# Hybrid decoder layer: the attention of a query block for all eight heads together, scores in two bank pairs

**Profiler page.** One profiled execution on the slowest core, in us unless ns is written; L12 is line 12 of the kernel. 1 busy time (PEld: TensorE's weight loads), 2 busy tenths in 40 slices (PEclk: granted clock), 3 DMA queues, 4 the chain that ended last, 5 costly groups with the idle time before them and its releaser, 6 DMA issues.

```text
span 2230.9 us, 29332 instructions
## 1 busy us (share of the span) xinstructions
PE 2198.6 (99%) x11957; PEld 1855.4 (83%) x11957; DVE 1154.4 (52%) x1997; ACT 826.8 (37%) x1328; POOL 153.1 (7%) x186
## 2 busy tenths in 40 slices
PE   7999999999999999999999999999999999999997
PEld 7878888888867888888877888888887799999997
DVE  5776535446376544534547454444546644444443
ACT  4773323243174322224338332223426532222223
POOL 1330000000041000000013000000003200000000
PEclk9999999999999999999999999999999999999999
DMA  7455224222634222222343422222254322222221
GB/s 270 155 190 179 92 87 151 95 95 76 226 114 170 95 95 95 90 99 88 139 172 111 170 95 96 94 94 95 86 180 149 116 100 82 94 87 81 91 87 67
DMA packets 78921, 264.77 MB, mean 119 GB/s; under 512 B 9521, under 2 KB 13825, under 8 KB 78772
## 3 DMA queue, kind: packets, MB, share of 16 engines
q1 hardware_dynamic: 73504, 246.58, 32.1%
q0 software_dynamic: 3232, 9.80, 1.3%
q10 hardware_dynamic: 2052, 6.53, 0.7%
HBM read 231.04 MB, written 32.84 MB: 118 GB/s over the span
## 4 chain that ended last, share of the span: by engine, by line
PE 92%; DVE 3%; ACT 2%; issue 1%; DMA 1%; POOL 1%; ACTq 0%; DVEq 0%; POOLq 0%
PE bank L724 29%; PE bank L726 29%; PE bank L725 29%; PE bank L886 1%; PE bank L855 1%; PE bank L868 1%; POOL s_p L611 1%; PE bank L896 1%; DMA out_y_p<-y_tok 1%; DVE s_p L1694 1%; PE bank L818 0%; ACT s_p L1293 0%; PE bank L765 0%; DMA xs_tok<-in_x_sample 0%; PE bank L749 0%
## 5 line engine op out<-in xcount | busy, mean ns | idle before, releaser
L724 PE MATMUL bank<-x_hi,w_hi 128*128 128x512 f32 (+1 forms) x2224 | 786.9, 354 | 4.6 <-DVE x_lo L1595 3.2
L726 PE MATMUL bank<-x_hi,w_lo 128*128 128x512 f32 (+1 forms) x2224 | 780.6, 351 | 0.0
L725 PE MATMUL bank<-x_lo,w_hi 128*128 128x512 f32 (+1 forms) x2224 | 779.1, 350 | 0.0
L1178 ACT ACTIVATE w_hi<-w_raw 128x1024 fp32r<-128x1024 f32 (+1 forms) x294 | 304.7, 1036 | 992.3 <-PE bank L726 961.2
L724 PEld LDWEIGHTS bank<-x_hi,w_hi 128*128 128x128 f32 x2224 | 419.1, 188 | 71.5 <-issue 11.7
L725 PEld LDWEIGHTS bank<-x_lo,w_hi 128*128 128x128 f32 x2224 | 419.4, 189 | 55.7 <-issue 1.0
L726 PEld LDWEIGHTS bank<-x_hi,w_lo 128*128 128x128 f32 x2224 | 418.8, 188 | 56.4
L724 PE MATMUL bank<-a_hi,w_hi 128*128 128x512 f32 (+1 forms) x1168 | 412.0, 353 | 2.8 <-DVE a_lo L1772 1.5
L1554 DVE TENSOR_TENSOR w_lo<-w_raw,w_hi 128x1024 fp32r<-128x1024 f32 (+1 forms) x294 | 351.4, 1195 | 122.0 <-ACT w_hi L1178 122.0
L726 PE MATMUL bank<-a_hi,w_lo 128*128 128x512 f32 (+1 forms) x1168 | 411.7, 352 | 0.0
L725 PE MATMUL bank<-a_lo,w_hi 128*128 128x512 f32 (+1 forms) x1168 | 410.9, 352 | 0.0
(11 more groups left out here) (308 smaller groups left out, 1603.1 us busy)
## 6 DMA issues: line engine op xcount, KB each, us to landing
w_raw<-in_units SPq DMA_DIRECT2D x222, 512.0 KB, 3.3
w_raw<-in_units SPq DMA_DIRECT2D x64, 448.0 KB, 3.1
w_hi<-keep SPq DMA_DIRECT2D x51, 512.0 KB, 3.3
w_lo<-keep SPq DMA_DIRECT2D x51, 512.0 KB, 4.4
w_kept<-keep SPq DMA_DIRECT2D x30, 512.0 KB, 4.2
keep<-w_hi SPq DMA_DIRECT2D x22, 512.0 KB, 5.1
keep<-w_lo SPq DMA_DIRECT2D x22, 512.0 KB, 6.1
x_tok<-in_x_prompt POOLq DMA_DIRECT2D x12, 512.0 KB, 5.5
```

What stands on the lines that cost most here:

```text
L724: nc.tensor.matmul(out, h, hi[:, kt, c0:c1], start=(first and kt == kts[0]), stop=False)
L725: nc.tensor.matmul(out, h, lo[:, kt, c0:c1], start=False, stop=False)
L726: mm = nc.tensor.matmul(out, l, hi[:, kt, c0:c1], start=False, stop=(kt == kt_of[u] - 1))
L1178: A(w_hi[:, slot(b, u), 0:n], w_raw[:, u % RAW, 0:n], ACT.Copy).then_inc(w_hi_ready, 1)
```

**Starting point.**

- median of 3 runs: 2234.45 us (2233.4 to 2234.64)
- the profiled execution, its own time: 2232.71 us
- its span: 2230.9 us
- mean granted TensorE clock: 0.997
- busy: PE, DVE, ACT, POOL: 2198.6, 1154.4, 826.8, 153.1 us
- the `mixers` stage: block 0, 1, 2, 3 begin at: 60.2, 608, 1143, 1678 us

**Task.**

```python
u = rmsnorm(x, g_mix)
z = u @ w_in + b_in                       # 2048 x 1024 by 1024 x 1792
q, k, v, xb, yb = split(z)
s = q @ k.T * 64**-0.5 - slope * dist     # 128 queries x 256 keys, per head
m = max(max(s), sink)
p = exp(s - m); p = p / (sum(p) + exp(sink - m))
attn = p @ v
xc = causal_conv(xb)                      # width 4
r, i = sigmoid(xc @ w_a), sigmoid(xc @ w_i)
a = exp(-8 * r * softplus(-lam)); b = sqrt(1 - a*a) * i * xc
h_t = a_t * h_(t-1) + b_t                 # the scan
mix = concat([attn, h * gelu(yb)])
h = x + mix @ w_out + b_out
y = h + (silu(gate) * up) @ w_ffn_out     # hidden 2816
```

**Patch.** Steps are issued by pairs, one query block at a time:

- The scores of even steps go to S and those of odd steps to TB (`banks_of`), so that both are issued in a row. All transposes go to S now, the gates to TB.
- PE's two `attend` of a query block also stand in a row; of one query block, they come after the scores of the next. `probs_T(s0)`, `gates(qb)` and `probs_T(s1)` stand apart from each other in the pair's second unit.
- The two transposes of a pair stand one and a quarter and one and three quarter units behind the pair's scores; before, each step's stood one and a half or one and three quarter units behind its own. The transposes of step 7 move ahead of the output projection.
- DVE's and ACT's orders are rewritten for a pair. ACT's `lru_gates` waits for a new signal `scanned` (the scan is over) in place of `lmix_f`, which waits at the square now. In query block 0, ACT copies the transposes of step 0 before it starts `exps(1)`.
- In block 0, DVE's two `w_lo` splits of a pair stand at the pair's end, after `probs_T(s1)`.

The count of matmuls, transposes, vector and scalar passes is unchanged. The diff, cut to its core:

```diff
+        def banks_of(s):
+            return TB if s % 2 else S
...
         def gate_banks(b, c):
-            return S if c else (V, G[(place_of(b, UH + 1, 0) + 2) % 3])
+            return TB if c else (V, G[(place_of(b, UH + 1, 0) + 2) % 3])
...
@@ PE, scores and probs_T
-                    elif s % 2 == 0 and s > 2:
-                        gates_read.wait(pe, b, s // 2)
+                    elif s == 1:
+                        read_in.wait(pe, b, UH)
+                        v_ready.wait(pe, b, 1)
+                    elif jp == 0:
+                        pTa_ready.wait(pe, b, s if qb > 1 else 1)
+                        pTb_ready.wait(pe, b, s if qb > 1 else 1)
+                    elif qb == 1:
+                        sc_read.wait(pe, b, 2)
                     else:
-                        sc_read.wait(pe, b, s)
+                        gates_read.wait(pe, b, qb)
...
@@ PE, the order
+                for qb in range(QB):
+                    s0, s1 = 2 * qb, 2 * qb + 1
+                    early = 2 if wide_at(b, UH + s0) else 0
+                    scores(s0)
+                    if qb == 0:
+                        unit(s0)
+                        scores(s1)
+                        unit(s1, 5 - early, lambda: gates(0), 6 - early, lambda: probs_T(0))
+                        continue
+                    scores(s1)
+                    if qb == 1:
+                        if wide_at(b, UH + s0):
+                            gates_read.wait(pe, b, 1)
+                        unit(s0, 4 - 2 * early, lambda: probs_T(1), 6 - early, lambda: attend(0), lambda: attend(1))
                     else:
...
+                        attend(s0 - 2)
+                        attend(s0 - 1)
+                        unit(s0)
+                    unit(s1, 2 - early, lambda: probs_T(s0), 5 - early, lambda: gates(qb), 6 - early, lambda: probs_T(s1))
...
@@ PE, into the output projection
                 part(0, recurrent[:2])
+                part(ahead[1][0], recurrent[:2], ahead[1][1])
                 attend(NUN - 2)
-                part(ahead[1][0], recurrent[:2], ahead[1][1])
-                probs_T(NUN - 1)
+                attend(NUN - 1)
                 part(ahead[2][0], recurrent[:2], ahead[2][1])
-                attend(NUN - 1)
...
@@ ACT, the order
+                for qb in range(QB):
+                    s0, s1 = 2 * qb, 2 * qb + 1
+                    exps(s0)
+                    if qb == 0:
+                        read_branch(s0)
+                        probs_T(s0)
+                        exps(s1)
...
+                        lru_gates(0)
+                        lru_decay(0)
+                        read_branch(s1)
+                        continue
+                    if qb == 1:
+                        probs_T(1)
+                        lru_root(0)
+                        exps(s1)
+                        attn_hi(0)
+                    else:
+                        attn_hi(qb - 1)
+                        exps(s1)
+                        lru_root(qb - 1)
+                    read_branch(s0)
+                    probs_T(s0)
+                    gelu_tanh(qb - 1)
+                    lru_gates(qb)
...
+                        probs_T(s1)
+                        lru_hi(qb - 1)
+                        lru_decay(qb)
+                    read_branch(s1)
...
@@ DVE, the order
+                for qb in range(QB):
+                    s0, s1 = 2 * qb, 2 * qb + 1
+                    softmax_1(s0)
+                    if qb == 0:
+                        softmax_2(s0)
+                        conv(0)
+                        conv_end(0)
+                        softmax_1(s1)
+                        probs_T(s0)
+                        softmax_2(s1)
+                        split(b, UH + s0 + RING)
+                        continue
+                    if qb == 1:
+                        lru_square(0)
+                        softmax_2(s0)
+                        probs_T(1)
+                        softmax_1(s1)
+                        conv(qb)
+                        conv_end(qb)
+                        softmax_2(s1)
+                    else:
+                        softmax_1(s1)
+                        softmax_2(s0)
+                        lru_square(qb - 1)
+                        conv(qb)
+                        softmax_2(s1)
+                        conv_end(qb)
+                    if qb == QB - 1:
+                        split(b, UH + s0 - 1 + RING)
+                    gelu_arg(qb - 1)
+                    lru_input(qb - 1)
+                    lru_scan(qb - 1)
+                    probs_T(s0)
+                    lru_mix(qb - 1)
+                    attn_lo(qb - 1)
+                    probs_T(s1)
+                    if qb < QB - 1:
+                        split(b, UH + s0 - 1 + RING)
+                    lru_lo(qb - 1)
+                    split(b, UH + s0 + RING)
```

More of the change, by code:

```diff
@@ L385, in hymba_layer @@
         lru_sqrt = Signal(sem("lru_sqrt"), LC)
+        scanned = Signal(sem("scanned"), LC)
         lmix_f = Signal(sem("lmix_f"), LC)
@@ L854, in scores @@
                         for jj in range(2):
-                            mm = nc.tensor.matmul(S[g][:, jj * 256:(jj + 1) * 256],
+                            mm = nc.tensor.matmul(banks_of(s)[g][:, jj * 256:(jj + 1) * 256],
                                                   qT[r, 2 * jp + jj, qb * P:(qb + 1) * P],
@@ L898, in gates, with unit @@
                     gates_done.by(mm)
-                for s in range(NUN):
-                    scores(s)
-                    if s >= 2:
-                        attend(s - 2)
+                def unit(s, *steps):
                     wide = wide_at(b, UH + s)
@@ L906, in mixers @@
                         gemm(b, wide, UH + s, x_hi, x_lo, None, None, 0)
[L907 to L921 removed]
+                    at = 0
+                    for step in (*steps, KT):
+                        if callable(step):
+                            step()
+                        elif step > at:
+                            gemm(b, wide, UH + s, x_hi, x_lo, None, list(range(at, step)), 1 if wide else None)
+                            at = step
+                for qb in range(QB):
[12 more added lines that the diff above has]
+                        unit(s0, 4 - 2 * early, lambda: probs_T(1), 6 - early, lambda: attend(0), lambda: attend(1))
+                    else:
+                        attend(s0 - 2)
+                        attend(s0 - 1)
+                        unit(s0)
+                    unit(s1, 2 - early, lambda: probs_T(s0), 5 - early, lambda: gates(qb), 6 - early, lambda: probs_T(s1))
                 def mix_ready(kt):
@@ L1299, in probs_T @@
                     av_done.wait(act, b, s - 1)
-                    pTa_ready.by(A(pT[:, s % 2, 0:4, :], TB[0][:, :].rearrange("p (n q) -> p n q", n=4), ACT.Copy))
+                    pTa_ready.by(A(pT[:, s % 2, 0:4, :], S[0][:, :].rearrange("p (n q) -> p n q", n=4), ACT.Copy))
                 def lru_gates(c):
                     gates_done.wait(act, b, c + 1)
-                    lmix_f.wait(act, b, c)
+                    scanned.wait(act, b, c)
                     src = gate_banks(b, c)
@@ L1315, in lru_decay @@
                         between()
+                    lmix_f.wait(act, b, c)
                     lru_exp.by(A(om[:, :], ra[:, :], ACT.Square))
@@ L1334, in attn_hi, with read_branch @@
                                  V[:, :].rearrange("p (c q) -> p c q", c=4), ACT.Copy))
-                for s in range(NUN):
-                    exps(s)
-                    if s >= 3 and s % 2 == 1:
-                        attn_hi((s - 3) // 2)
-                    if s == NUN - 1:
-                        lru_hi(LC - 2)
-                    if s % 2 == 1:
-                        if b == 0 and s == 1:
-                            act.wait_ge(setup_done, 3)
-                        lru_gates(s // 2)
+                def read_branch(s):
                     kind, c = ORDER[s]
                     u = UH + s
-                    if s >= 1:
-                        probs_T(s - 1)
                     if kind == "x":
@@ L1779, in attn_lo @@
                                      a_hi[:, 0:4, qb * P:(qb + 1) * P], ALU.subtract))
-                for s in range(NUN):
-                    softmax_1(s)
-                    if s >= 3 and s % 2 == 1:
-                        lru_input((s - 3) // 2)
-                        lru_scan((s - 3) // 2)
-                        lru_mix((s - 3) // 2)
-                        attn_lo((s - 3) // 2)
-                    if s >= 2 and s % 2 == 0:
-                        lru_square((s - 2) // 2)
-                        conv(s // 2)
-                    if s >= 4 and s % 2 == 0:
-                        lru_lo((s - 4) // 2)
-                    kind, c = ORDER[s]
-                    if s == 0:
-                        conv(0)
-                    softmax_2(s)
-                    if s >= 1:
-                        probs_T(s - 1)
```

(11 more changed lines are left out.)

57 lines of the change are left out of this document (20 added, 37 removed).

**Forecast.** PE, busy 99% of the span, was taken as the bound. Blocks 0 to 3 summed as 5.0 + 0.15 + 0.15 + 0.5 = +5.8 us on 2232.7: 2238.5, as median 2240.3; range 2234.0 to 2247.5.

**Outcome.** About level: a run takes 0.39% more time than it did.

The changed kernel takes 2242.82 us (median of 6 runs, 2241.45 to 2244.0), the kernel before beside it 2234.55 (2233.15 to 2235.41): the ratio is 1.0039, 95% interval 1.0029 to 1.0050. It is slower by 8.3 us where +5.8 was forecast, inside the range of 2234.0 to 2247.5. The profiled execution took 2242.26 us, its span is 2240.5.

What follows compares the result with a forecast made beforehand.

Steps and rivals of the forecast that it cites:

- PE's own work: On PE in each block: joining scores and products of two steps saves group starts, 1.5 us a block, 6 in four.
- Wait (a): Start of each block: PE's step 1 transposes wait for POOL, as ACT copies step 0's transposes before exps(1); 0.9 us.
- Wait (b): Start of each block: step 3's transposes wait for DVE's copy of step 2's, which stands behind the scan; 1.1 us.
- Wait (c): Start of each block: the next scores wait for the copies of step 3; 0.3 us.
- The first gates: PE's first gates of a block come 0.3 us earlier, since softmax_2 no longer stands between the convolution's halves.
- The steady pair: Later pairs of steps in blocks 1 to 3 last 18.7 us, with DVE and POOL delivering in time.
- the ring: Block 0: weight load, high split, exps, DVE's passes and low split close a circle of 21.1 us against PE's 19.7.
- Block 3's end: At block 3's output projection, what PE won waits for the recurrent chain of ACT and DVE; +0.5 us, 0 to +1.5.
- Rival 1: Loads are not late enough, so block 0 gives only +1.9 and the sum is +2.7: 2237.2; chance 0.24.
- Rival 2: Faster: PE's groups win 6 us, lateness at starts and in block 0 doesn't come, old waits go: 2225.8; chance 0.11.
- Rival 3: Slower by more: grouping saves nothing, +6, 2246.3, or table loads hold ACT again, +10, 2250.5; chance 0.09.
- rival 4: The order is changed and PE never notices, all its waits staying as they are: 2234.5; chance 0.04.

Runs made afterwards that it cites:

- e4: The changed kernel with ACT starting exps(1) ahead of its copy of step 0's transposes, as the kernel before did: 2236.04 us.
- e5: The changed kernel with DVE's copy of step 2's transposes ahead of the recurrent input and scan in the second pair: 2241.89 us.
- e6: The changed kernel with the edits of e1 and e4, and both DVE copies of transposes early in the second pair: 2233.30 us.
- e11: The changed kernel with e1's splits, e4's order, and DVE multiplying one of a step's four heads in blocks 1 to 3: 2228.67 us.
- e1: The changed kernel with DVE's first low split of a pair moved earlier than the pair's end in block 0: 2238.82 us.
- e2: The changed kernel with POOL multiplying only two of a step's four heads, so the output differs: 2239.76 us.
- e9: The changed kernel with two DVE passes (input product, last mix product) cut to one column, POOL's work whole, output differs: 2233.79 us, one run.

**Why the prediction was right, and which terms were off.**

- **PE's own work**: forecast -1.5 a block. Measured by the groups' costs: scores and products together 0.47 saved, twice (forecast 0.56); apart 2.23 + 2.08 against 4.58, 0.27 (0.36); the last products 2.08 against twice 1.21, 0.34 (0.35); gates alone cost 1.71 to 1.72, the 1.72 of the earlier trace rows, so nothing (0.3). Sum 1.55. The prediction's upper bound of 7.4 is 7.3 by its own terms. The groups were less good than taken, the gates better.
- **Wait (a)**, POOL ahead of step 1's transposes: forecast 0.9, measured 0.7 (the prediction's own terms for PE add up to 7.3 and not 7.2, so 0.8); its cause, the copy ahead of `exps(1)`, is shown by e4. In block 0 it was 1.4.
- **Wait (b)**, DVE's copy: forecast 1.1, measured 1.1 by the timeline, 1.3 by the group's cost. The sum of passes was right (its "six tiles" are paid, rightly, as four: 2.8 us); the remedy it suggests was not (e5, e6, e11), since POOL ends at the same time and DVE's chain as a whole is late.
- **Wait (c)**, the next scores: forecast 0.3, measured 0.1.
- **The first gates**: forecast 0.3 earlier; their wait was 0.3 longer instead in all three blocks (1.3, 0.8 and 0.6 became 1.6, 1.1 and 0.9). In blocks 2 and 3 this repeats (1.1 and 0.9 in e1, 1.0 and 1.1 in e5), in block 1 it lies within the scatter told above. `softmax_2` did leave the convolution. Yet the convolution lies beside POOL now and takes 3.8 us from its first copy to its last pass, where 3.54 stood with `softmax_2` in it, in each of the three blocks.
- **The steady pair**: forecast 18.7, "POOL's multiplications take 3.8 a step and have over 0.9 in hand. No new wait here." This step failed. POOL took 5.0 and 5.5 us a step, 10.5 in a row, and every later pair lasted 19.11: 0.43 x 2 = 0.86 us a block. With the gates' 0.6 and 0.2 of wait (b) that is 1.66; waits (a) and (c) took 0.4 of it back and PE's own work 0.05, which leaves the 1.2 that blocks 1 and 2 had over the forecast. The row taken was POOL's duration beside the work of the old order; the change moved what lies beside it. e2 gives the 18.7 back, and e9 shows that single DVE passes make the length.
- **Block 0**: forecast +5.0, measured +5.4, the ring to the digit (21.1), though DVE's slower passes fill what was laid as a wait of 0.6; shown by e1, whose -4.16 leaves what the start's waits make. e4 lies on top of it only in part.
- **Block 3's end**: forecast +0.5, measured +0.76 for the block.
- **The rivals.** The table loads never drained (first pass 0.01 behind them, as the earlier trace rows). Rival 1, loads not late, is out by e1. Rival 2, faster, needed the lateness to be absent; e11 reaches its sign only by taking it away with other orders. Rival 3's "grouping saves nothing" is out by the 1.55 above, rival 4 by the waits (a) and (b).

Why the total still lay inside the range: what was missed, 1.2 us in blocks 1 and 2 each, is small beside block 0's 5.4, which the forecast had.

What the rows show of POOL's slowness: one of its instructions takes 0.92 beside passes that read PSUM or beside none, and beside a two-operand pass that it is ahead of, 1.82 beside the two products of the square, 1.37 beside the scan, 1.08 and 1.23 beside the convolution's, and e9's cut of two passes took 1.03 us away. The Trainium skill has a rule for this that the prediction missed: SBUF — State Buffer (Who interferes with whom) says that a VectorE instruction with two inputs in SBUF contends with a GpSimd instruction that reads SBUF, and that whichever comes second is blocked until the first is done. The trace agrees on which passes disturb and which don't, and on both sides paying by turns (the convolution's own passes took 0.84 where 0.75 stood before). It agrees on the length too, the scan's included. Two more of POOL's instructions:

```profile
667.80 1.37 POOL L618 TENSOR_SCALAR s_p<-s_p,rec 128x256 f32<-128x256 f32 x1
...
669.15 1.43 POOL L618 TENSOR_SCALAR s_p<-s_p,rec 128x256 f32<-128x256 f32 x1
```

The first ends at 669.17 and the scan had ended at 668.44, 0.73 us earlier; the second ends 0.71 after the pass at 669.17, and the one at 660.06 ends 0.74 after the pass at 660.46. The scan began 0.66 us ahead of POOL's instruction, so only the rest of it was left to wait for. That fits its costing 0.45 and not 1.30.

**What to carry to other kernels.**

A duration is a row of one neighbourhood. When a change moves passes of VectorE past GpSimd's work, cost GpSimd's instructions anew by what will lie beside them, and give a slack of 0.9 us on such a chain no credit. Where weights come through a ring of two buffers, add up the whole circle (free, load, split, and all that stands on the engines between) and compare it with the period: two misplaced splits cost 4.2 us in block 0, where the regrouping saved some 1.6. And after a regrouping has paid on the bound engine, look for the price in the orders of the others: moving ACT's one early copy back was worth some 6 us in the four blocks. Before you read a difference, look whether a piece that the edit can't reach scatters by as much.

**What the runs showed of the hardware.**

DVE pays in this too: beside POOL's first step of a block, its convolution passes take 0.84 to 0.87 us each, 0.75 before, and in blocks 1 to 3 a copy of three columns takes 0.39 to 0.42 against 0.17. Waits of 0.1 to 0.3 us that repeat in each pair don't show in a list of waits; they were found only as groups that cost 1.16 and 1.03 where 0.88 is their price, and made 2.6 us together. The first gates' wait in block 1 was between 0.95 and 1.6 us in the ten changed orders, and up to 0.54 us apart in executions with the same order up to there; what makes it so is left open.
